# A decoder step on eight cores: gate products moved between value products, state increments behind a pair level, 44 tiles on VectorE, small loads later, a weight in four pieces, filler products

## Chip, cores and metric

The kernel runs as one program on the 8 cores of one Trainium2 chip, each core with its own 128 tokens of the prompt and its own sample. The metric is the device time of the slowest core, in microseconds.

## The reference

Two layers of a decoder trunk for a prompt of 1024 tokens and 8 samples of 8 tokens each, all in float32. Every sub-layer is normed and then shifted, scaled and gated by a vector that a condition `c` makes (`silu(c) @ ada_w + ada_b`, twelve chunks of 512 columns per layer). Only the first, even layer matters here:

```python
def hgrn2(q, f_logit, val, lb, S0):
    log_f = logaddexp(log(lb), log1p(-lb) + log_sigmoid(f_logit))   # decay of each key row
    k = (1 - lb) * sigmoid(-f_logit)
    # per chunk, b = cumsum(log_f):
    a = einsum(q, exp(b_t - b_s), k)              # pairs inside the chunk
    o = (q * exp(b)) @ S + a @ val
    S = exp(b_last) * S + (k * exp(b_last - b)).T @ val

def even_mixer(h, w_in, w_out, ...):
    q_a, f_a, i_a, g_a, q_b, k_b, v_b = split(h @ w_in)
    o_a, S_new = hgrn2(q_a, f_a, i_a, lb, S0)
    o_a = rms(o_a) * hg_g * silu(g_a)
    o_b = stick_breaking(q_b, k_b, v_b)           # attention, with paged keys for the samples
    return concat(o_a, o_b) @ w_out
```

Then come the MLP, the odd layer (pooling and convolution) and its MLP.

## The kernel before

**Tiling.** A core holds its inputs with the features on the partitions: 8 tiles of 128 features. Its own rows are in `HN` (264 columns: the chunk before its own, its own 128 tokens, 8 sample tokens), the 768 older rows in `HO`. The weights come through `core.stream`, a ring of 3 slots of 2 MB (`[128, 8 * 512]`); a slot is loaded once the TensorE product that follows its last use has signalled (`release`). `weight_uses` lists the uses in order, and each chunk takes the slot that comes free first. One slot is given to the tiles (below) for most of the even layer.

**Order of the even layer.** `JOBS` is the list of products of the projection: `ff` (the decay logits of the own rows, 4 products that take all of weight `f`), `q` (4), `is`, `i`, `is+`, `i` (values of the recurrence), `k` (4 times 3 pieces), `v` (7 products of 512 columns), `vs`, `v`, `vs+`, then `g` (4 gates) and `b` (4 queries). TensorE computes them in this order into two banks in turn (`job`), ScalarE copies each out (`s_ev`), and a product waits for the copy of the one two before it. Behind certain numbers of the list, `recurrence(n)` puts the work of the recurrence: turns of keys, the state increments (`increments`, after jobs 16 and 17), the eight levels of pair products (`pairs`, after jobs 13, 15, 17, 19, 21, 23, 25 and 26), the inner outputs (after 28). Everything else on ScalarE and VectorE has its place in such a hand-written order too. The last two jobs of each older chunk (`f`, `i`, from `LATE` on) are done inside the attention loop, in halves, behind the first score products (`fill`).

**A level of pairs** takes all four engines in turn: VectorE writes differences of log decays (`diff`), ScalarE exponentiates them (`level_exp`, at a fixed place behind a copy), VectorE multiplies keys and queries (`scaled`), TensorE multiplies them (`pairs`), VectorE copies them under a mask (`keep`). The product of level `l` waits for the copy of level `l - 1`.

**The conditioning.** Layer 0 needs its first four chunks at the very start (`ada0`, on TensorE: `product` for each, `copy` by ScalarE, `turn`, `finish` by VectorE). Of the others, 5 are multiplied on TensorE in the even layer (`ADA_EARLY`, each ahead of a job in `ADA_BEFORE`), 5 later, and 10 on VectorE as 40 tiles of 128 x 1024: `tiles(upto)` multiplies each with each of the two condition rows and sums (L1200, two instructions a tile). SyncE loads the tiles in 4 buffers inside one ring slot, each when the tile four before it is done. Once VectorE has finished all, it frees the slot, and the weight `i` of the older rows is loaded there.

**Start.** SyncE issues constants, own rows, the `ada` chunks, `f`, `q`, then the old rows in four parts (L512). ScalarE issues `c`, the vectors and five small loads (L849 to L853: page table, iota, attention bias, the two halves of `lower`, the lower bounds), then squares the own rows (L860); TensorE sums the squares. ScalarE modulates `h` tiles 0, 3 and 6, VectorE the rest. VectorE then waits for `lower` (`s_small`), computes the lower bounds with one exponential on ScalarE (L920, right behind the copy of `f` product 0), and adds the squares of the old rows (L1113), which ScalarE makes behind the copies of `f` 1 to 3. After `q` product 1 TensorE sums them over the partitions (L681).

## Time and profile before

| | us |
|---|---|
| median of 3 runs (877.74 to 881.7) | 877.98 |
| the profiled execution | 877.6 |
| its span, slowest core (0) | 875.8 |
| spans of all cores | 868.2 to 875.8 |
| TensorE busy | 807.8 (92%) |
| VectorE busy | 337.1 (38%) |
| ScalarE busy | 229.3 (26%) |
| mean granted TensorE clock, core 0 | 0.963 |

The span runs from the first to the last instruction of the program on a core. A share of 92% for TensorE is a mean over stages: from 300 us on it hardly stops, before that it does, and the rows further down are mostly from there. The granted clock is 1.00 at 2.4 GHz and 0.50 at 1.2 GHz; a value between is a stretch with both. The even layer's projections end, and the first attention scores begin, at 288 us.

### The profile page before, as it was taken

The page shows a single profiled execution, that of the slowest core. Times are in us where ns is not written, and L with a number is a line of the kernel's source. Part 1 is how long each engine was busy: PE and PEld are TensorE (multiplying, and loading weights), DVE is VectorE, ACT ScalarE, POOL GpSimd, SP SyncE. Part 2 cuts the span into 40 slices and gives each one's busy share as a digit, 9 for nine tenths or more (in the row PEclk, how much of TensorE's full clock was granted, in tenths as well). Part 3 has the DMA queues.
Part 4 walks back from the last instruction along what each step waited for, and adds up shares of the span by engine and source line. Part 5 has one row for each costly group of instructions (what it writes and reads, how often), then busy time and mean ns, then how long its engine had stood idle before and what let it go on. Part 6 is the DMA issues. An engine that isn't in the chain of part 4 may idle for free. (4 is left out here: it accounts for less than half of the span.)

```text
span 875.8 us, 11185 instructions; the slowest of 8 cores (868.2 to 875.8 us)
## 1 busy us (share of the span) xinstructions
PE 807.8 (92%) x4568; PEld 611.2 (70%) x4568; DVE 337.1 (38%) x750; ACT 229.3 (26%) x539; POOL 30.7 (4%) x46
## 2 busy tenths in 40 slices
PE   5499996998998899999998899999998999999996
PEld 3185663654538455555483669999996997899996
DVE  1178716766785233343355131110002892211001
ACT  3055300110021334334345142221102225211000
POOL 0000000000003000000012000000000060000000
PEclk9789996999898899999998999999999999999999
DMA  8979443546888800000203398566565366988850
GB/s 261 328 231 315 154 145 96 182 166 221 281 260 266 293 1 0 1 1 0 97 2 108 110 318 332 217 236 245 209 265 199 146 151 237 330 306 285 286 194 26
DMA packets 23523, 164.24 MB, mean 188 GB/s; under 512 B 6056, under 2 KB 7848, under 8 KB 15280
## 3 DMA queue, kind: packets, MB, share of 16 engines
q1 hardware_dynamic: 19600, 135.81, 45.4%
q10 hardware_dynamic: 2592, 23.51, 8.0%
q0 software_dynamic: 1280, 4.20, 1.6%
q8 instruction: 37, 0.61, 0.3%
q14 instruction: 14, 0.11, 0.1%
HBM read 161.69 MB, written 1.82 MB: 187 GB/s over the span
## 5 line engine op out<-in xcount | busy, mean ns | idle before, releaser
L587 PE MATMUL PS<-weights,even_h_old 128*128 128x512 f32 x288 | 133.8, 613 | 3.5 <-DMA weights<-in_even_in 3.5
L1513 PE MATMUL PS<-trunks_h,weights 128*128 128x166 f32 (+1 forms) x896 | 121.6, 294 | 4.8 <-ACT trunks_h L1555 4.4
L1513 PEld LDWEIGHTS PS<-trunks_h,weights 128*128 128x128 f32 x896 | 117.7, 190 | 8.9 <-issue 5.4
L587 PEld LDWEIGHTS PS<-weights,even_h_old 128*128 128x128 f32 x288 | 55.9, 197 | 69.7 <-issue 66.0
L1513 PE MATMUL PS<-trunks_hidden,weights 128*128 128x166 f32 (+1 forms) x768 | 99.7, 291 | 0.0
L1513 PEld LDWEIGHTS PS<-trunks_hidden,weights 128*128 128x128 f32 x768 | 99.1, 190 | 0.0
L589 PE MATMUL PS<-even_h_new,weights 128*128 128x166 f32 (+1 forms) x320 | 62.0, 357 | 6.8 <-DMA weights<-in_even_in 4.7
L589 PEld LDWEIGHTS PS<-even_h_new,weights 128*128 128x128 f32 x320 | 55.4, 204 | 13.1 <-DMA weights<-in_even_in 5.9
L1636 DVE TENSOR_TENSOR trunks_hidden<-trunks_hidden 128x166 f32<-128x166 f32 (+1 forms) x64 | 20.2, 316 | 111.3 <-ACT trunks_hidden L1578 111.3
L1263 DVE TENSOR_TENSOR even_z_then_w<-PS,even_biases 128x474 f32<-128x474 f32 (+1 forms) x24 | 14.3, 596 | 101.2 <-PE PS L700 101.2
L1200 DVE SCALAR_TENSOR_TENSOR even_ada_products<-weights,even_c_rows 128x1024 f32<-128x1024 f32 x40 | 48.7, 1217 | 7.2 <-DMA weights<-in_ada_tiles 7.2
L1200 DVE SCALAR_TENSOR_TENSOR weights<-weights,even_c_rows 128x1024 f32<-128x1024 f32 x40 | 48.7, 1219 | 0.0
L1572 ACT ACTIVATE trunks_squares<-PS 128x166 f32<-128x166 f32 (+1 forms) x32 | 9.6, 299 | 138.9 <-PE PS L1513 138.9
L1578 ACT ACTIVATE trunks_hidden<-PS 128x166 f32<-128x166 f32 (+1 forms) x64 | 19.0, 297 | 102.3 <-PE PS L1513 102.3
L1513 PE MATMUL PS<-trunks_h,trunks_weights_more 128*128 128x166 f32 (+1 forms) x320 | 43.2, 294 | 0.0
L589 PE MATMUL PS<-even_h_old,weights 128*128 128x384 f32 x128 | 43.0, 492 | 0.0
L1598 DVE TENSOR_TENSOR trunks_squares_sum<-trunks_squares_sum,trunks_squares 128x166 f32<-128x166 f32 (+1 forms) x20 | 6.3, 316 | 94.3 <-ACT trunks_squares L1572 94.3
L1513 PEld LDWEIGHTS PS<-trunks_h,trunks_weights_more 128*128 128x128 f32 x320 | 42.4, 190 | 0.0
L990 ACT ACTIVATE even_soft<-even_z_then_w 128x474 f32<-128x474 f32 (+1 forms) x24 | 13.3, 554 | 102.1 <-DVE even_z_then_w L1263 99.2
L240 PE MATMUL PS<-weights,c_silu 128*24 128x512 f32 x192 | 27.8, 703 | 12.3 <-DMA weights<-in_ada 12.2
L589 PEld LDWEIGHTS PS<-even_h_old,weights 128*128 128x128 f32 x128 | 24.2, 192 | 18.6 <-issue 3.1
L1513 PE MATMUL PS<-mixed,weights 128*128 128x166 f32 (+1 forms) x224 | 31.5, 303 | 3.9 <-PEq L135 3.0
(288 smaller groups left out, 977.2 us busy)
## 6 DMA issues: line engine op xcount, KB each, us to landing
weights<-in_w SPq DMA_DIRECT2D x24, 2048.0 KB, 9.9
weights<-in_ada_tiles SPq DMA_DIRECT2D x40, 512.0 KB, 4.7
trunks_weights_more<-in_w SPq DMA_DIRECT2D x8, 2048.0 KB, 9.7
weights<-in_ada SPq DMA_DIRECT2D x7, 2048.0 KB, 15.6
weights<-in_even_in ACTq DMA_DIRECT2D x6, 2048.0 KB, 12.1
weights<-in_ada ACTq DMA_DIRECT2D x5, 2048.0 KB, 10.2
weights<-in_even_in SPq DMA_DIRECT2D x3, 2048.0 KB, 11.0
weights<-in_even_out SPq DMA_DIRECT2D x2, 2048.0 KB, 9.2
```

Of the source, the lines that this page charges most:

```text
L240: m = pe.matmul(core.PS[r:r + 2 * GRP, self.bank, :], core.cz[:, k, 2 * GRP - 2 - 2 * g:4 * GRP - 2 - 2 * g], w[:, k * HALF:(k + 1) * HALF ...
L587: m = pe.matmul(bank, a(k), w[:, k * HALF:(k + 1) * HALF], start=(k == 0), stop=(k == KT - 1))
L589: m = pe.matmul(bank, w[:, k * HALF + a * P:k * HALF + (a + 1) * P], tokens(k, *b), start=(k == 0), stop=(k == KT - 1))
L990: act.activation(x, buf(zw, m), ACT.Abs).then_inc(s_aa, 1)
L1200: dve.scalar_tensor_tensor(out=to, in0=tile(i), scalar=1.0, in1=cs[:, r, :], op0=ALU.mult, op1=ALU.mult, accum_out=core.mod[:, at, r:r + 1 ...
L1263: dve.tensor_tensor(buf(zw, m), by_head(exponent(m)), biases[:, key_chunk(m), h[0]:h[-1] + 1].unsqueeze(2).to_broadcast([P, len(h), PW]), ...
L1513: m = pe.matmul(PS[:, n % BANKS, 0:N], a, b, start=(k == 0), stop=(k == len(pairs) - 1))
L1572: act.activation(sq[:, u, :], bank, ACT.Square).then_inc(s_sq[j], 1)
L1578: act.activation(HID[:, u, :], bank, ACT.Relu).then_inc(s_ev, 1)
L1598: dve.tensor_tensor(acc[:, :], sq[:, 0, :] if u == 1 else acc[:, :], sq[:, u, :], ALU.add).then_inc(s_acc[j], 1)
L1636: dve.tensor_tensor(HID[:, u, :], HID[:, u, :], HID[:, u, :], ALU.mult).then_inc(s_hid, 1)
```

## The change

- The four gate products `g` stand between value products 2 and 3, not behind all of them. With them moves the order in which `g`, `b` and the `ada` chunks are fetched and the slots they get.
- The three state increments on VectorE stand behind the masked copy, the scaling and the tiles of level 1, not ahead of them. Levels 6 and 7 are followed by two tiles each, not one.
- Chunk 2 of layer 1's conditioning is taken from TensorE and done on VectorE: 44 tiles, 4 `ada` chunks in the even layer. `ada.finish` stands behind all tiles, and a norm coefficient is made by the group that holds the later of its two chunks.
- The weight `f` of the own rows is loaded in four pieces of 512 KB, one for each `ff` product, each with its semaphore; the weight is laid out anew for this, and the old `f` products read it through a view of four runs.
- Filler products, whose result nobody reads: 7 after the second `ada` chunk, 7 after the third, 1 before the turn, 4 after it.
- The five small loads are issued by ScalarE behind `ada0.copy`; VectorE's row numbers, which need two of them, are computed behind the modulation.
- The old `i` weight is fetched by SyncE behind the last tile, not by ScalarE behind the last `b` product. ScalarE preloads the exponential's table before value product 3, not before `b`.

```diff
+    def fetch_parts(self, eng, name, sems):
+        chunk, i = {u[0]: u[1] for u in self.uses}[name], self.slot[name]
+        eng.wait_ge(self.s_used[i], self.turn[name])
+        for p, sem in enumerate(sems + [self.s_in[i]]):
+            part = slice(p * KT * P, (p + 1) * KT * P)
+            eng.dma_start(self.places[i][:, part], chunk[:, part]).then_inc(sem, 16)
...
-        if 2 * m_at in chunks:
+        if 2 * m_at + 1 in chunks:
...
-    + [("k", (p, b)) for p in range(HT) for b in range(3)] + [("v", j) for j in range(NCH - 1)] + [("vs", 0), ("v", NCH - 1), ("vs+", 0)] \
-    + [(t, p) for t in "gb" for p in range(HT)] + [(t, j) for j in PRE for t in "fi"]
+    + [("k", (p, b)) for p in range(HT) for b in range(3)] + [("v", j) for j in range(3)] + [("g", p) for p in range(HT)] \
+    + [("v", j) for j in range(3, NCH - 1)] + [("vs", 0), ("v", NCH - 1), ("vs+", 0)] + [("b", p) for p in range(HT)] + [(t, j) for j in PRE for t in "fi"]
...
-ADA_EARLY = range(2, 7)
-ADA_BEFORE = {JOBS[n]: [(1, c)] for n, c in zip((15, 18, 26, 28, 30), ADA_EARLY)}
-TILED = (range(4, 12), range(0, 2))
+ADA_EARLY = range(3, 7)
+ADA_BEFORE = {JOBS[n]: [(1, c)] for n, c in zip((15, 18, 21, 33), ADA_EARLY)}
+TILED = (range(4, 12), range(0, 3))
...
-            core.stream.load(sp, ("q", 0))
+            core.stream.load(sp, ("ada", 0, 3))
+            core.stream.fetch_parts(sp, ("f", 0), s_fp)
+            core.stream.fetch(sp, ("q", 0))
...
             load_tiles(len(TILES))
+            core.stream.fetch(sp, ("i", 1))
...
+            def keep_awake(n):
+                for _ in range(n):
+                    pe.matmul(PS[:, 0, 0:NEARLY], cols(core, "ones"), core.const[:, 0:NEARLY], start=True, stop=True)
             for g in range(4):
                 ada0.product(pe, g)
+                if g in (1, 2):
+                    keep_awake(7)
...
+            keep_awake(1)
             ada0.turn(pe)
+            keep_awake(4)
...
+                    elif t == "f":
+                        m = pe.matmul(bank.rearrange("p (q n) -> p q n", n=P), a(k),
+                                      w.rearrange("p (q k n) -> p k q n", q=HT, k=KT)[:, k], start=(k == 0), stop=(k == KT - 1))
+                    elif t == "ff":
+                        m = pe.matmul(bank, w[:, (a * KT + k) * P:(a * KT + k + 1) * P], tokens(k, *b), start=(k == 0),
+                                      stop=(k == KT - 1))
...
+                if n < HT - 1:
+                    pe.wait_ge(s_fp[n], 16)
+                    return core.stream.places[core.stream.slot[c]]
...
-            act.dma_start(core.row[:, :], core.ins["page_table"].to_broadcast([P, NPG])).then_inc(s_pg, 16)
-            act.dma_start(core.iota[:, :], core.ins["iota"]).then_inc(s_pg, 16)
-            act.dma_start(core.bias[:, :], core.ins["sb_bias"].to_broadcast([P, SBH])).then_inc(s_small, 16)
-            act.dma_start(lower[:, 0:HALF], core.ins["lb_row"].to_broadcast([P, HALF])).then_inc(s_small, 16)
-            act.dma_start(lower[:, HALF:LBW], core.ins["vectors"][:, VEC["lb"][0]:VEC["lb"][1]]).then_inc(s_small, 16)
...
             ada0.copy(act)
+            act.dma_start(core.row[:, :], core.ins["page_table"].to_broadcast([P, NPG])).then_inc(s_pg, 16)
+            act.dma_start(core.iota[:, :], core.ins["iota"]).then_inc(s_pg, 16)
+            act.dma_start(core.bias[:, :], core.ins["sb_bias"].to_broadcast([P, SBH])).then_inc(s_small, 16)
+            act.dma_start(lower[:, 0:HALF], core.ins["lb_row"].to_broadcast([P, HALF])).then_inc(s_small, 16)
+            act.dma_start(lower[:, HALF:LBW], core.ins["vectors"][:, VEC["lb"][0]:VEC["lb"][1]]).then_inc(s_small, 16)
...
-            FETCH = {8: ("k", 0), 12: chunk(0), 15: chunk(1), 18: ("v", 0), 24: chunk(2), 26: chunk(3), 28: chunk(4), 30: ("g", 0),
-                     34: ("b", 0), 38: ("f", 1)}
+            FETCH = {8: ("k", 0), 12: chunk(0), 15: chunk(1), 18: chunk(2), 21: ("v", 0), 24: ("g", 0), 31: chunk(3), 33: ("b", 0),
+                     38: ("f", 1)}
...
-            for c in range(3):
-                increment(c)
-            tiles(6)
             for l in range(1, LEVELS):
...
-                tiles(tiles.next + (2 if l <= 5 else 1))
+                tiles(tiles.next + 2)
+                if l == 1:
+                    for c in range(3):
+                        increment(c)
             tiles(32)
             finish_tiles(0, dve, mine)
-            ada.finish(dve, mine)
             tiles(len(TILES))
             finish_tiles(1, dve, mine)
+            ada.finish(dve, mine)
```

## Rows read from the trace of the kernel before

**Rows 1.** The page, its first line.
```profile
span 875.8 us, 11185 instructions; the slowest of 8 cores (868.2 to 875.8 us)
```
**Rows 2.** Stretches: length, busy us by engine, granted clock, DMA share, GB/s.
```profile
60.00:65.00 5.00, 5.00 (x33) 4.74 (x33) 4.58 (x5) 3.63 (x7) 0.00 (x0) 1.00 0.18 52
...
140.00:150.00 10.00, 10.00 (x42) 5.18 (x42) 6.79 (x15) 0.00 (x0) 0.00 (x0) 0.59 0.35 105
...
230.00:240.00 10.00, 10.00 (x23) 5.38 (x23) 4.46 (x9) 0.00 (x0) 0.00 (x0) 0.66 0.99 336
...
300.00:340.00 40.00, 40.00 (x130) 20.39 (x130) 16.11 (x26) 16.80 (x29) 0.00 (x0) 1.00 0.09 36
```
**Rows 3.** Waits of TensorE, 0 to 330 us: us in total, times, longest.
```profile
PE PS L240 <- DMA weights<-in_ada: 12.2, 5, 4.6
...
PE PS L606 <- DVE even_pairs L1176: 7.7, 1, 7.7
PE PS L589 <- DMA weights<-in_even_in: 4.7, 2, 3.8
```
**Rows 4.** TensorE's timeline: start, us, work [idle before it, and what ended that].
```profile
23.08 1.92 PE L240 MATMUL PS<-weights,c_silu 128*24 128x512 f32 x16 [0.99 <-DMA weights<-in_ada]
...
37.20 3.63 PE L240 MATMUL PS<-weights,c_silu 128*24 128x512 f32 x16 [4.64 <-DMA weights<-in_ada]
...
45.53 20.75 PE L589 MATMUL PS<-even_h_new,weights 128*128 128x264 f32 x96 [2.09 <-ACT even_h_new L875]
66.12 1.45 PE L681 MATMUL PS<-k_T,const 128*128 128x384 f32 x4
...
138.68 0.60 PE L606 MATMUL PS<-even_scratch 128*128 128x30 f32 x2 [7.71 <-DVE even_pairs L1176]
...
199.96 7.13 PE L587 MATMUL PS<-weights,even_h_old 128*128 128x512 f32 x16
...
232.13 9.45 PE L587 MATMUL PS<-weights,even_h_old 128*128 128x512 f32 x16
...
262.11 9.28 PE L589 MATMUL PS<-even_h_new,weights 128*128 128x166 f32 x64 [0.94 <-DMA weights<-in_even_in]
275.18 12.23 PE L589 MATMUL PS<-even_h_new,weights 128*128 128x166 f32 x64 [3.79 <-DMA weights<-in_even_in]
...
292.72 6.45 PE L587 MATMUL PS<-weights,even_h_old 128*128 128x512 f32 x8 [3.47 <-DMA weights<-in_even_in]
...
304.83 3.60 PE L587 MATMUL PS<-weights,even_h_old 128*128 128x512 f32 x8
```
**Rows 5.** ScalarE's timeline (ACTq: a load issued from its queue), 0 to 300 us.
```profile
1.65 0.45 ACTq L849 DMA_DIRECT2D row_numbers<-in_page_table  x1
...
5.00 0.68 ACTq L853 DMA_DIRECT2D even_lower<-in_vectors  x1
...
51.42 0.63 ACT L920 ACTIVATE v<-v 128x516 f32<-128x516 f32 x1
```
**Rows 6.** DMA issues, 0 to 60 us: KB each, us from issue to landing.
```profile
row_numbers<-in_page_table ACTq DMA_DIRECT2D x1, 4.0 KB, 14.8
...
even_lower<-in_vectors ACTq DMA_DIRECT2D x1, 2.0 KB, 37.7
```
**Rows 7.** VectorE's timeline, 0 to 330 us.
```profile
57.88 7.33 DVE L1113 TENSOR_TENSOR k_T<-k_T 128x768 f32<-128x768 f32 x7
...
131.08 0.69 DVE L1187 TENSOR_TENSOR even_sample_state<-even_sample_state,PS 128x512 f32<-128x512 f32 x1 [3.43 <-PE PS L630]
...
209.72 1.21 DVE L1200 SCALAR_TENSOR_TENSOR even_ada_products<-weights,even_c_rows 128x1024 f32<-128x1024 f32 x1
...
230.34 1.22 DVE L1200 SCALAR_TENSOR_TENSOR even_ada_products<-weights,even_c_rows 128x1024 f32<-128x1024 f32 x1
...
238.25 1.23 DVE L1200 SCALAR_TENSOR_TENSOR even_ada_products<-weights,even_c_rows 128x1024 f32<-128x1024 f32 x1 [5.54 <-DMA weights<-in_ada_tiles]
```
**Rows 8.** DMA issues, 226.7 to 227 us.
```profile
weights<-in_ada ACTq DMA_DIRECT2D x1, 2048.0 KB, 12.1
```

More of the change, by code:

```diff
@@ L397, in even_layer @@
         s_tused = [sem(f"ada_tile_used{i}") for i in range(TILE_BUFS)]
+        s_fp = [sem(f"f_columns_in{p}") for p in range(HT - 1)]
         s_crow, s_cs, s_row0 = sem("c_rows_mm"), sem("c_rows_out"), sem("ada_tile_row0")
@@ L966, in _ @@
                     ada.copy(act)
-                if JOBS[n] == ("b", 0):
+                if JOBS[n] == ("v", 3):
                     act.preload_act_table_set("natural_log_exp_and_others")
@@ L978, in _ @@
                     core.stream.fetch(act, FETCH[n])
-                if n == number["b", HT - 1]:
-                    core.stream.fetch(act, ("i", 1))
             def soft(m):
@@ L1073, in _ @@
             mine.step(dve.tensor_copy(core.X[:, :, :], HN[:, :, OWN - NOLD:NT - NOLD]))
-            dve.wait_ge(s_pg, 32)
-            dve.scalar_tensor_tensor(out=core.row[:, :], in0=core.row[:, :], scalar=float(PAGE), in1=core.iota[:, :],
-                                     op0=ALU.mult, op1=ALU.add).then_inc(s_pg, 16)
             dve.wait_ge(s_xrt, 1)
@@ L1093, in _ @@
                 m.then_inc(s_h_dve, 1)
+            dve.wait_ge(s_pg, 32)
+            dve.scalar_tensor_tensor(out=core.row[:, :], in0=core.row[:, :], scalar=float(PAGE), in1=core.iota[:, :],
+                                     op0=ALU.mult, op1=ALU.add).then_inc(s_pg, 16)
             dve.wait_ge(s_small, 48)
@@ L1955, in tall_chunks, with even_chunks @@
     return np.ascontiguousarray(w.reshape(FT, P, -1, P).transpose(2, 1, 0, 3).reshape(-1, P, FT * P))
+def even_chunks(w):
+    out = chunks(w)
+    f = out[1].reshape(P, KT, HT, P)
+    out[1] = f.transpose(0, 2, 1, 3).reshape(P, KT * HALF)
+    return out
 def ada_tiles(w):
@@ L1978 @@
         "vectors": vectors, "sb_bias": a["sb_bias"], "lb_row": a["hgrn_lb_logits"],
-        "ada": np.concatenate([chunks(w) for w in a["ada_w"]]), "even_in": chunks(a["even_w_in"][0]),
+        "ada": np.concatenate([chunks(w) for w in a["ada_w"]]), "even_in": even_chunks(a["even_w_in"][0]),
         "ada_tiles": ada_tiles(a["ada_w"]),
```

## The prediction

> **What bounds the kernel now.** The page first: the slowest core's span is 875.8 us [rows 1], the profiled execution took 877.6, the median of the runs shown is 877.98. The sum below is made against 877.6 (1.8 us around the span), 0.4 under the median. Then the table of stretches: from 300 us on TensorE is busy in every microsecond at a granted clock of 1.00 [rows 2], and what it waits for later is short. So whatever TensorE reaches earlier at 300 us is kept, and all that the change touches lies before that. In the waits of TensorE before 330 us [rows 3] the reader sees 12.2 us for weight chunks of the conditioning (`ada`), one wait of 7.7 us for VectorE's masked copy, and 4.7 us for weights of `even_in`. A wait is dear twice: after the 7.7 us the next ten microseconds have a clock of 0.59 [rows 2], and 230 to 240 us has 0.66 though TensorE was busy, so the value product after it takes 9.45 us where one at full clock takes 7.13 [rows 2, 4]. TensorE's timeline gives the points that I follow [rows 4]: the sum of squares of the old rows (job after `q` 1) at 66.12, the third pair level at 138.68, the first old `f` product at 292.72, the first old `i` product at 304.83.
>
> **Start-up, fillers.** The fourth `ada` chunk is multiplied at 37.20 in 3.63 us; the second took 1.92 at full clock [rows 4]. Fourteen filler products of 305 columns go into the two waits of over 4 us before chunks three and four. One is two passes of some 0.26 us (read off the passes of 264 and 512 columns), so seven take 3.6 us and fit. I take the full clock for chunk four (1.7 us saved) and for the turn behind it (0.9), and 1.2 us because 0.44 MB of small loads no longer share the engines up to there. The first `f` product could then begin some 3.8 us before its 45.53 [rows 4].
>
> **Start-up, small loads.** These are what I expect to go wrong. ScalarE issues five of them (page table, iota, bias and the two halves of `lower`) behind the `ada` copy instead of at 1.65 us. Issuing them took from 1.65 to 5.68, 4.0 us of ScalarE's queue [rows 5], and queued behind them is its modulation of `h` tile 0, for which TensorE waits. So the first `f` product begins 1.9 us earlier, not 3.8, at 43.6. Worse is their landing. Before, the page table landed 14.8 us after its issue at 1.65, the last of `lower` 37.7 us after 5.00 [rows 5, 6]: 16.4 and 42.7, so four loads of 128 rows took 26.3 us, 6.6 each, about what one 2 MB chunk takes on SyncE's queue (chunks two to four are taken up from 23.08 to 37.20, 7.1 each). I read this as one row of the small load going with one 16 KB row of a chunk. After the change they are issued from 38.6 to 42.6 and have 40 rows per engine. Beside them stand the last third of `f` (now 4 KB rows), `q` (8 rows of 16 KB per engine, to about 48.5) and the old rows (32 rows of 6 KB in 10 us). That takes 11, 8 and 21 small rows, and the last of `lower` lands at about 56.3.
>
> The Trainium skill ("DMA: Bandwidth & Descriptors", Queues, rings and completion order) says that each DMA engine takes turns between queues a whole packet at a time, 9 to 17 descriptors being typical. By that estimate the last small load would leave with the last old rows, at 58.5, and my sum would be 2 us higher; the trace has the same alternation but does not tell rows from packets.
>
> VectorE waits for these loads, then subtracts, ScalarE takes one exponential (0.8 and 0.63; it stands right behind the first `f` copy in its queue [rows 5]), VectorE needs 5.8 for `lower` and 7.3 for the sums of old squares [rows 7]: 14.6 us from landing to the last sum. ScalarE is held meanwhile, so the copies of `f` 1 to 3 are late and TensorE waits at `f` 3 (4 us), at `q` 1 and at the sum. That sum is reached at 56.3 + 14.6 = 71.0 in place of 66.1: **4.9 us lost**. Behind it everything keeps its order (the old rows are normed well before the first `k` product wants them), so all shifts by it. Bounds: loads at 50 or earlier, 1.5 to 3.6 us gained; at 59, 7.7 lost. `f` in four pieces gains nothing, since the chunk has landed whole by 42 and TensorE comes at 43.6; its new view in the old `f` products reads as many columns, 0 either way.
>
> **Increments behind a pair level.** Before, VectorE sat in the three increments until 131.8, then did two tiles, a difference and the masked copy, for which TensorE waited from 131.0 to 138.68 [rows 4, 7]. Now that copy comes before, while TensorE is in `k` (1,1). What is late next: VectorE's scaling of level 3 waits for an exponential on ScalarE behind the copy of `k` (1,1), then two tiles (4.6) stand in front of increment 0, and increment 2 on TensorE needs its bank. VectorE gets there at about 138, TensorE at 135.3: a wait of 2.7 instead of 7.7, **5.0 saved**. Pairs, chunk and the first of `k` behind the old wait ran 3.6 us longer than their like at full clock; at 2.7 us I count no loss of clock, **3.6 saved** (bound 0).
>
> **One chunk less on TensorE.** Its product goes: **1.9 saved** (1.92 [rows 4]). The first three of the four come where chunks came before, and are there in time.
>
> **Gates between values.** The `g` weight is fetched after the first value product and has 17 us to land: no wait (before 0.9). `b` is fetched after value product 5 and has some 17 us: no wait of 3.8 and no slow `b` products (12.23 against 9.28 for the same 64 passes of `g` [rows 4], 2.9). The wait of 2.0 for chunk 5 is gone, and with it I count the slow inner outputs and value product as gone (1.0 and 2.4). Together **13.1 saved**. New is the wait for the last chunk: it is fetched only after value product 3 (about 226), with one product of 7 us in front of it, and a chunk fetched amid the tile stream took 12.1 us [rows 8]: TensorE waits about 5.5, and by the two waits of 3.8 and 7.7 us before, which cost 2.9 and 3.6 in clock, 3.0 more: **8.5 lost** (bounds: 1 us of wait and no clock loss if it lands in 8 us; 6 and 4).
>
> **The end of the stretch.** The old `f` weight is fetched when `b` 0 is copied, about 270.5, and lands 12 us later; TensorE waits for it as before, 0.4 less. Four more tiles are 9.2 us of VectorE (nine took 209.72 to 230.34, 2.29 each [rows 7]), hidden behind TensorE unless VectorE is late. From 206, 28 tiles end at 270.1, the three finishing steps 2.0, and each weight chunk in the stream holds it up: 5.5 for the last `ada` chunk as before, and 3.7 for `b` (before 1.7 for `g`, with the finish hidden in it): 281.3. Then SyncE fetches the `i` weight, which lands at 292 to 295. TensorE wants it 12.1 us after the `f` product (304.83 less 292.72), at 294. So it just fits; ahead of it in SyncE's queue are only tiles.
>
> **Sum.** 4.9 - 5.0 - 3.6 - 1.9 - 13.1 + 8.5 - 0.4 = -10.6: 877.6 - 10.6 = **867.0 us**. Chance 0.45, with a range of its own of 862.5 to 871.
>
> **Rivals.** (a) *The small loads cost nothing*: served quicker than one for one, they land by 50. For it: they are 0.26 MB. Against it: 6.6 us for each before. The first sum is then reached at 62.5 to 64.6, not 71.0: 6.4 to 8.5 less, about **860**. 0.20. (b) *VectorE's tiles become the bound*: the old `f` weight is in the tile stream too and holds it up by another 5.5 [rows 7]. VectorE ends at 287, `i` lands at 297 to 300, TensorE loses 3 to 6: about **872**. It decides once VectorE ends after 284. 0.20. (c) *Slower, by the small loads*: each takes 6.6 us whatever the other queue carries, five of them from 39.9 to 72.6. Then the sum of squares comes at 87.2, 16.3 later: **883**. For it: the rate of rows 6. Against it: the engines are 0.18 busy from 60 to 65 us [rows 2], when nothing is left to take turns with. It turns the sum to slower by 0.5% from a landing at 71. 0.08. (d) *The fillers don't do what they are for*: at half clock seven take 7.3 us and delay chunks three and four, the `h` tiles come some 6 us later: about **873**. For it: the fourth chunk's 3.63 us now; against it: the second ran at 1.92. 0.05. The rest, 0.02, is in no case.
>
> **How the numbers follow.** The range reaches from (a) to (b): **859 to 875**. It leaves out (c) and the ends of (a), (b) and (d), some 0.2. A run of this kernel tells about 0.5%, 4.4 us, from no change: faster is under 873.6. That is the forecast, (a) and most of (b): 0.81; the same, from (b) and (d): 0.10; slower, from (c) and a rest: 0.09.
>
> **What would show it.** Chunk four's product at 1.9 us; the small loads landing near 56, a wait of TensorE at `f` 3 and the sum of old squares near 71; a wait near 3 us, not 7.7, ahead of the third pair level; a wait of about 5 us for an `ada` chunk near 235 and none for `g` or `b`; VectorE's last tile at about 281. The prediction is wrong if that sum stands before 65 or after 75, or if the first old `i` product waits for its weight.

## The result, and the profile after

The changed kernel takes 1.0068 times the time of the kernel before (95% interval 1.0045 to 1.0092): about **6 us slower**, where 10.6 us faster was predicted. The median of its 14 runs is 894.37 us, beside 878.11 for the kernel before; runs in which the throttle slowed one half of the chip lift this median and are left out of the ratio, and where such a run was profiled, the figures below name the cores that they are taken from. The profiled execution took 888.43 us.

The page of the changed kernel, its first line, and the spans and clocks of its cores:

```profile
span 886.7 us, 11256 instructions; the slowest of 8 cores (867.3 to 886.7 us)
```
```profile
core 1: 886.7 us, clock 0.969
...
core 3: 885.6 us, clock 0.961
...
core 5: 867.3 us, clock 0.976
```

The fastest core (867.3) is even a little below the fastest of before (868.2); the slowest is 10.9 above [rows 1]. The metric takes the slowest.

Waits of TensorE, 0 to 330 us, core 1 (answers to [rows 3]):

```profile
PE PS L611 <- ACT even_f L1005: 10.7, 1, 10.7
...
PE PS L248 <- DMA weights<-in_ada: 7.6, 2, 6.1
PE PS L614 <- DMA weights<-in_even_in: 5.1, 1, 5.1
PE PS L657 <- DVE even_states L1218: 2.8, 1, 2.8
PE PS L608 <- DMA weights<-in_even_in: 2.6, 1, 2.6
```

The 7.7 us at the pairs are now 2.8 (L657), as predicted, and the waits for `g` and `b` are gone. Two entries are new and large: 10.7 us in the `ff` products (L611) for a copy by ScalarE, and 5.1 us for the old `i` weight (L614). The 6.1 us for a chunk (L248) are the wait ahead of the last chunk, which I had expected. TensorE's timeline, core 1 (answers to [rows 4]):

```profile
35.22 1.92 PE L248 MATMUL PS<-weights,c_silu 128*24 128x512 f32 x16
...
41.19 10.92 PE L611 MATMUL PS<-even_h_new,weights 128*128 128x264 f32 x48
62.78 5.74 PE L611 MATMUL PS<-even_h_new,weights 128*128 128x264 f32 x16 [10.68 <-ACT even_f L1005]
...
75.59 1.61 PE L711 MATMUL PS<-k_T,const 128*128 128x384 f32 x4 [1.91 <-DVE k_T L1141]
...
246.77 3.63 PE L248 MATMUL PS<-weights,c_silu 128*24 128x512 f32 x16 [6.13 <-DMA weights<-in_ada]
...
289.08 5.13 PE L608 MATMUL PS<-weights,even_h_old 128*128 128x512 f32 x8 [2.60 <-DMA weights<-in_even_in]
...
307.76 6.02 PE L614 MATMUL PS<-weights,even_h_old 128*128 128x512 f32 x8 [5.12 <-DMA weights<-in_even_in]
```

The first `ff` product starts 4.3 us earlier than before, yet the sum of the old squares (L711) comes at 75.59 in place of 66.12. Why, the two other engines show. ScalarE and then VectorE, core 1 (answers to [rows 5, 7]):

```profile
37.21 0.34 ACTq L895 DMA_DIRECT2D row_numbers<-in_page_table  x1
...
39.39 0.67 ACTq L899 DMA_DIRECT2D even_lower<-in_vectors  x1
...
45.02 0.39 ACT L1005 ACTIVATE even_f<-PS 128x264 f32<-128x264 f32 x1 [2.43 <-PE PS L611]
61.73 0.63 ACT L950 ACTIVATE v<-v 128x516 f32<-128x516 f32 x1 [16.32 <-DVE v L1124]
62.27 0.37 ACT L1005 ACTIVATE even_f<-PS 128x264 f32<-128x264 f32 x1
```
```profile
61.00 0.69 DVE L1124 TENSOR_TENSOR v<-even_lower 128x516 f32<-128x516 f32 x1 [9.91 <-DMA even_lower<-in_vectors]
...
68.19 7.34 DVE L1141 TENSOR_TENSOR k_T<-k_T 128x768 f32<-128x768 f32 x7
...
284.87 1.22 DVE L1228 SCALAR_TENSOR_TENSOR weights<-weights,even_c_rows 128x1024 f32<-128x1024 f32 x1
289.39 1.22 DVE L1228 SCALAR_TENSOR_TENSOR even_ada_products<-weights,even_c_rows 128x1024 f32<-128x1024 f32 x1 [3.29 <-DMA weights<-in_ada_tiles]
...
295.16 0.06 DVE L1263 MEMSET even_ada_products<- 128x1 f32 x1
```

ScalarE copies `f` 0 at 45.02 and then stands 16.32 us at the exponential of the lower bound, which waits for VectorE, which waits for the last small load. The copies of `f` 1 to 3 and the squares of the old rows are queued behind it. And VectorE ends its tile stream at 295.16; the old `i` weight, fetched behind that mark, is there at 307.7.

The means over all eight cores, read from the timelines of each, say where the time goes; e10 and e13 are two experiments of below:

| start of, us | before | changed | e10 | e13 |
|---|---|---|---|---|
| first `ff` product | 44.8 | 41.6 | 42.9 | 43.0 |
| sum of old squares | 65.5 | 75.8 | 64.2 | 64.3 |
| third pair level | 137.8 | 143.6 | 131.9 | 131.8 |
| first scores | 286.2 | 286.1 | 274.5 | 266.6 |
| VectorE's end of tiles | 274.3 | 292.4 | 282.2 | 274.7 |
| first old `i` product | 301.8 | 303.5 | 290.9 | 283.8 |
| end | 873.4 | 877.5 | 862.5 | 858.2 |

By these the changed kernel loses 10.3 us up to the sum, wins 4.5 from there to the third pair level and 5.9 from there to the scores, loses 1.8 from the scores to the old `i` product, and 2.4 behind it.

### The profile page after: what moved, and what is told of

It reads as the page before. It is cut to its first block and busy times, and to the rows that moved or that the text cites. A ratio compares the mean times of both kernels' runs of the same rounds, so it can differ in the third digit from the quotient of the medians.

```text
span 886.7 us, 11256 instructions; the slowest of 8 cores (867.3 to 886.7 us)
## 1 busy us (share of the span) xinstructions
PE 810.0 (91%) x4590; PEld 614.7 (69%) x4590; DVE 346.5 (39%) x765; ACT 228.8 (26%) x539; POOL 31.7 (4%) x46
## 5 line engine op out<-in xcount | busy, mean ns | idle before, releaser
L614 PE MATMUL PS<-weights,even_h_old 128*128 128x512 f32 x192 | 87.9, 608 | 5.1 <-DMA weights<-in_even_in 5.1
L614 PEld LDWEIGHTS PS<-weights,even_h_old 128*128 128x128 f32 x192 | 37.0, 196 | 50.3 <-issue 44.4
L1228 DVE SCALAR_TENSOR_TENSOR even_ada_products<-weights,even_c_rows 128x1024 f32<-128x1024 f32 x44 | 53.6, 1218 | 14.7 <-DMA weights<-in_ada_tiles 14.7
L1228 DVE SCALAR_TENSOR_TENSOR weights<-weights,even_c_rows 128x1024 f32<-128x1024 f32 x44 | 53.7, 1219 | 0.0
L616 PE MATMUL PS<-even_h_new,weights 128*128 128x166 f32 (+1 forms) x256 | 45.1, 335 | 0.4 <-ACT even_f L1005 0.4
L616 PEld LDWEIGHTS PS<-even_h_new,weights 128*128 128x128 f32 x256 | 40.9, 197 | 4.0 <-issue 0.9
L616 PEld LDWEIGHTS PS<-even_h_old,weights 128*128 128x128 f32 x128 | 23.9, 190 | 19.1 <-issue 3.7
## 6 DMA issues: line engine op xcount, KB each, us to landing
weights<-in_w SPq DMA_DIRECT2D x24, 2048.0 KB, 10.1
```

Of the source, the lines that this page charges most:

```text
L614: m = pe.matmul(bank, a(k), w[:, k * HALF:(k + 1) * HALF], start=(k == 0), stop=(k == KT - 1))
L616: m = pe.matmul(bank, w[:, k * HALF + a * P:k * HALF + (a + 1) * P], tokens(k, *b), start=(k == 0), stop=(k == KT - 1))
L1228: dve.scalar_tensor_tensor(out=to, in0=tile(i), scalar=1.0, in1=cs[:, r, :], op0=ALU.mult, op1=ALU.mult, accum_out=core.mod[:, at, r:r + 1 ...
```

## The experiments

Ratios are against the kernel before, timed on the same chip as the experiment; e1 to e4, e9 to e12 and e13 to e15 are three such groups. e5 to e8 gave no ratio, and three of them (e5, e6, e8) were repeated as e10, e12 and e11. A difference of two ratios is turned into time at 881 us, the median of the kernel before in these groups.

**e1: the small loads back at the start, in the changed kernel.**

Only the first of the five moved lines is shown; VectorE's row numbers go back too.

```diff
             act.dma_start(core.vec[:, :], core.ins["vectors"]).then_inc(s_vec, 16)
+            act.dma_start(core.row[:, :], core.ins["page_table"].to_broadcast([P, NPG])).then_inc(s_pg, 16)
...
             ada0.copy(act)
-            act.dma_start(core.row[:, :], core.ins["page_table"].to_broadcast([P, NPG])).then_inc(s_pg, 16)
```

> The changed kernel with one part undone: the five small loads of ScalarE's queue and the row-number operation on VectorE stand where they stood before the change. Theory 1 (the place of the small loads costs about 10 us at the start and that is the whole miss): the sum of the old squares comes at 64 to 67 us in place of 75.6, and nearly all of it reaches the end: 8 to 10 us below the changed kernel, ratio to the kernel before 0.994 to 0.998. Theory 2 (VectorE's 44 tiles and the fetch of the old i weight behind them hold the end of the product stage, whatever the start does): VectorE's last tile moves by the 4 to 5 us that its own start moves, the first old i product by no more, and the time falls by 4 us or less: ratio 1.001 to 1.004.

Ratio 0.9925 (0.9897 to 0.9952). The sum of the old squares stands at 63.8 to 65.6 on all cores. Against the changed kernel this is 0.0143 of 881 us, 12.6 us: theory 1 holds, with more than the 10 us at the start. It is not the whole miss, though: e1 is 6.6 us below the kernel before, and the forecast was 10.6 with a loss of 4.9 at the start already in it. TensorE's waits, core 1, 0 to 330 us:

```profile
PE PS L248 <- DMA weights<-in_ada: 10.0, 3, 6.9
PE PS L614 <- DMA weights<-in_even_in: 5.2, 1, 5.2
PE PS L608 <- DMA weights<-in_even_in: 3.5, 1, 3.5
```

The 10.7 us are gone; the 5.2 for the `i` weight stay, and it lands at 296.3, as TensorE starts on it.

**e2: the small loads late, in the kernel before.** The same edit the other way round: the `+` and `-` of e1 exchanged.

> The kernel before with this part alone: the five small loads issued behind ScalarE's copy of the chunk sums, the row-number operation behind the modulation. Theory 1: the sum of the old squares comes at 75 to 76 us in place of 66, and the time rises by 7 to 10 us: ratio 1.008 to 1.011. The rival that I predicted with (a loss of 4.9 us at the sum, 71.0): ratio 1.005 to 1.006. If waits further on absorb the delay (the 7.7 us at the increments is a wait for VectorE, which starts late as well, so I do not expect it): ratio below 1.003.

Ratio 1.0108 (1.0073 to 1.0143), 9.5 us slower, with the sum at 74.6 to 78.1 (mean 76.3, before 65.5). Nothing further on absorbs it. This one part is enough to turn the kernel before slower, and without it (e1) the changed kernel is faster: it explains the sign of the result.

**e3: the changed kernel with its late small loads, but what waits for them moved behind the old squares.** First ScalarE's exponential, then VectorE's sums of the old squares, which now stand ahead of the wait for the row numbers and for `lower`.

```diff
-                if t == -8:
-                    act.wait_ge(s_lb0, 1)
-                    act.activation(fl_lb[:, 1, :], fl_lb[:, 0, :], ACT.Exp).then_inc(s_lbx, 1)
...
                 if t == -4:
+                    act.wait_ge(s_lb0, 1)
+                    act.activation(fl_lb[:, 1, :], fl_lb[:, 0, :], ACT.Exp).then_inc(s_lbx, 1)
...
+            for k in range(1, KT):
+                dve.wait_ge(s_osq, k + 1)
...
```

> The changed kernel with its late small loads, but what consumes them moved: the exponential of the lower bound on ScalarE stands behind the squares of the old rows, and VectorE's lower bound arithmetic (with the row-number operation) behind the adding of these squares. Theory 1a (the loss is the order: in-order ScalarE and VectorE stand at a wait for the last small load while the old rows lie ready): the sum of the old squares comes at 63 to 66 us while the first f product stays at 41, and the time is that of the kernel with early small loads or 1 to 3 us less. Theory 1b (the loss is the DMA queues: the small loads push the old rows back): the last old rows still land at 58 to 61, the sum comes at 70 or later, and less than half of the 10 us is got back. Theory 2: the same small step as it expects of the kernel with early small loads.

Ratio 0.9976 (0.994 to 1.0013). The sum comes at 63.9 to 68.0 (mean 65.7, e1 64.4): the order of two in-order engines made nearly all of the loss at the sum, not the bandwidth (1a). A rest may be the DMA queues: the last old rows land at 60.8 to 65.1, in e1 at 60.6 to 61.7. But in time 4.5 us are missing to e1, which neither 1a nor 1b said. VectorE's timeline, core 5:

```profile
65.95 2.02 DVE L1122 TENSOR_TENSOR k_T<-k_T 128x768 f32<-128x768 f32 x2 [1.61 <-ACT k_T L913]
...
69.36 3.38 DVE L1130 RECIPROCAL v<-v 128x516 f32<-128x516 f32 x1 [0.70 <-ACT v L956]
...
75.15 7.04 DVE L1143 TENSOR_TENSOR even_h_old<-even_h_old,k_T 128x768 f32<-128x768 f32 x8
```

The arithmetic (67.9 to 75.1) now stands in front of the scaling of the old rows, and the first `k` product starts at 90.3 to 95.8, in e1 at 86.7 to 88.3. That fits the missing 4.5 us; no run moved the arithmetic behind the scaling as well.

**e4: the increments behind a pair level, in the kernel before** (40 tiles as before).

```diff
-            for c in range(3):
-                increment(c)
-            tiles(6)
...
-                tiles(tiles.next + (2 if l <= 5 else 1))
+                tiles(tiles.next + 2)
+                if l == 1:
+                    for c in range(3):
+                        increment(c)
```

> The kernel before with this part alone: the three increments of the state stand behind the second level of pairs on VectorE with its two tiles, 40 tiles in all as before. The wait of TensorE ahead of the third increment falls from 7.7 us to about 3, as it did in the changed kernel. If what lies behind keeps it: 5 to 8 us less, ratio 0.991 to 0.995. If VectorE's tile stream takes it back (its tiles pushed later by the earlier pair work) or the clock gives it back: ratio 0.997 or more.

Ratio 0.9963 (0.994 to 0.9986), 3.3 us. From the sum to the third pair level it takes 67.5 us in place of 72.4 (means of cores 0 to 3), so the wait's 5 us are there; from that level to the scores 148.0 in place of 147.9: the 3.6 us of clock that I booked behind the wait came to nothing. The ratio lies between my two expectations.

**e5, e10: e1 with the old `i` weight in quarters**, each fetched when its tile buffer is free. TensorE waits for all four semaphores ahead of the first old `i` product.

```diff
-            core.stream.fetch(sp, ("i", 1))
+            for b in range(TILE_BUFS):
+                sp.wait_ge(s_tused[b], len(TILES) // TILE_BUFS)
+                part = slice(b * D, (b + 1) * D)
+                sp.dma_start(core.stream.places[slot][:, part], chunk[:, part]).then_inc(
+                    s_iq[b] if b < TILE_BUFS - 1 else core.stream.s_in[slot], 16)
```

> The changed kernel with the small loads back at the start (as in the first experiment), and the old i weight fetched in four quarters, each as soon as the tile buffer that holds its place has had its last tile, instead of whole behind VectorE's last tile and sums. Theory 2 (with the start repaired, the end of the tile stream with the whole transfer behind it is what the end of the product stage waits for; the first experiment had VectorE done at 279 to 286 us and the weight 10 to 13 us later, at the very moment of the first old i product): three quarters leave up to 7 us earlier, the last one is a quarter as long, the weight is complete some 7 us earlier, and the time falls by 4 to 8 us against the first experiment: ratio to the kernel before 0.984 to 0.988. The rival (the old f weight, for which TensorE also waits, or TensorE's own work is next within 2 us): ratio 0.990 or more.

> The kernel of the fifth experiment again, since no ratio came out there. Its profile there showed the weight landing before TensorE asks for it, no wait ahead of the first old i product, and undisturbed cores at 852 to 865 us where the first experiment has 859 to 874. If the wait for the i weight was what was left of the miss behind the start: ratio 0.984 to 0.989. If the old f weight or the throttle takes its place: 0.990 to 0.993.

e10: ratio 0.9884 (0.9845 to 0.9923). No core waits for the `i` weight at its first old product any more (in e1 up to 5.2 us). Against e1 the ratio is 3.6 us lower, but the two intervals overlap and the groups differ: the wait is shown to be gone, its price is not clear of noise.

**e6, e12: 44 tiles, in the kernel before.** With them come, as in the changed kernel, the fetch of the old `i` weight by SyncE behind the last tile, two tiles behind each level, and `ada.finish` behind all tiles; the fetch of the fifth early chunk goes.

```diff
-ADA_EARLY = range(2, 7)
-ADA_BEFORE = {JOBS[n]: [(1, c)] for n, c in zip((15, 18, 26, 28, 30), ADA_EARLY)}
-TILED = (range(4, 12), range(0, 2))
+ADA_EARLY = range(3, 7)
+ADA_BEFORE = {JOBS[n]: [(1, c)] for n, c in zip((15, 18, 26, 30), ADA_EARLY)}
+TILED = (range(4, 12), range(0, 3))
```

> The kernel before with 44 tiles on VectorE alone: chunk 2 of the second layer leaves TensorE, chunks 3 to 6 keep the places 15, 18, 26 and 30, the order of the products stays, the old i weight goes out behind the last tile. By the terms of my sum this takes from TensorE the 1.9 us of one chunk and most of the 3.8 us wait ahead of one of the later chunks, ratio 0.993 to 0.996, if the old i weight does not hold it back. The rival: VectorE ends its tiles at 281 to 285 us in place of 271 to 279 and the weight lands 12 us behind, at 294 to 298, less than 5 us before what the kernel before has: ratio 0.996 to 1.000.

> The kernel of the sixth experiment again, since no ratio came out there (kernel before, 44 tiles on VectorE, order kept). Its undisturbed cores ended at 859 to 869 us against 868 to 876 before: ratio 0.992 to 0.995. If this comes out, and the gates between the values need no more than what the first experiment has, the move of one chunk to VectorE is the larger part of what the change gains behind its start.

e12: ratio 0.9992 (0.9964 to 1.002): nothing, against my expectation. Yet the cores gain on the mean: the mean of the eight spans, over the runs that make the ratio, is 869.0 us beside 872.7, but the slowest core stays where it was (878.3 beside 878.9), and the metric takes the slowest. In the profiled execution the first scores come 2.3 us earlier by the mean, but on core 0 TensorE then waits 6.0 us for the old `f` weight, where the kernel before waits 3.5 [rows 4]:

```profile
PE PS L590 <- DMA weights<-in_even_in: 6.4, 2, 5.0
PE PS L588 <- DMA weights<-in_even_in: 6.0, 1, 6.0
```

**e7: the new order of products alone, in the kernel before.**

```diff
-ADA_BEFORE = {JOBS[n]: [(1, c)] for n, c in zip((15, 18, 26, 28, 30), ADA_EARLY)}
+ADA_BEFORE = {JOBS[n]: [(1, c)] for n, c in zip((15, 18, 21, 33, 36), ADA_EARLY)}
```

`JOBS` is that of the changed kernel, and the fetches follow it.

> The kernel before with the new order of products alone (gate products between value products) and still 40 tiles, so that two chunks instead of one have to pass through the place that the gate weight leaves. The waits for the g and b weights and the slow products behind them go (13.1 us in my sum), and two waits for the last two chunks and one for the b weight come in, of some 5 us each by the one that the changed kernel shows, with their clock loss: ratio 0.998 to 1.006. If the order alone is worth what I took it for, with a single chunk wait as the changed kernel has: ratio 0.990 to 0.994.

No ratio. On core 2 of its profile (span 874.3, clock 0.963) the wait for `b` is 6.4 us, for a chunk 3.7, for the old `f` weight 2.9: 13.0 us in all, where core 2 of the kernel before waits 11.5 for weights from 150 us on. The waits moved and did not shrink; what that costs in time is not shown by this run.

**e15: e1 with the old order of products.** `JOBS` and the fetches are those of the kernel before, with four early chunks.

```diff
-ADA_BEFORE = {JOBS[n]: [(1, c)] for n, c in zip((15, 18, 21, 33), ADA_EARLY)}
+ADA_BEFORE = {JOBS[n]: [(1, c)] for n, c in zip((15, 18, 26, 30), ADA_EARLY)}
```

> The kernel of the first experiment (changed kernel, small loads at the start) with the order of the products of before: all value products, then all gate products, the four early chunks at 15, 18, 26 and 30. It keeps 44 tiles, the increments behind the second level, the f weight in four parts and the fillers. If the new order is worth its terms in my sum (waits for the g and b weights, slow products, against the new chunk wait: 4.6 us less with it, most of which the first experiment shows): ratio 0.997 to 0.999 against the first experiment's 0.9925. If the order gives nothing because VectorE's end and the old i weight hold the stage anyway: 0.991 to 0.994.

Ratio 0.9873 (0.9838 to 0.9908), not above e1 but 4.6 us below it, and below both of my expectations; the intervals just overlap. So the new order is worth nothing here, and may cost something. By the means TensorE reaches the scores at 281.0, where e1 (cores 0 to 3) has 274.3, but the first old `i` product at 292.3, where e1 has 294.0. The waits, core 4, 100 to 330 us:

```profile
PE PS L616 <- DMA weights<-in_even_in: 10.4, 2, 8.1
PE PS L657 <- DVE even_states L1218: 2.8, 1, 2.8
```

This core pays 10.4 us for `g` and `b`, then none for the old `f` weight, which was fetched long before, and 0.2 for `i`. On the other cores the wait for `f` is at most 0.6 us (in e1 1.9 to 3.8); for `i` cores 3 and 7 still wait 3.1 and 1.7.

**e8, e11: e1 without the fillers.**

```diff
-                if g in (1, 2):
-                    keep_awake(7)
...
-            keep_awake(1)
             ada0.turn(pe)
-            keep_awake(4)
```

> The changed kernel with the small loads at the start and without the filler products (the f weight still in four parts). If the fillers hold the clock: the fourth chunk's product takes 3.5 us in place of 1.9 and the first f products run at half clock, the first f product comes 1 to 3 us later and the time is 1 to 3 us above the first experiment: ratio 0.994 to 0.996. If the start is set by the weights' landing alone: 0.9925 as in the first experiment, within 0.2%.

> The kernel of the eighth experiment again, since no ratio came out there (changed kernel, small loads at the start, no fillers). Its profile had the first f product 1.7 us later and the sum of the old squares about 0.7 us later than the first experiment, so: ratio 0.993 to 0.995, 0.5 to 2 us above the first experiment.

e11: ratio 0.9967 (0.9938 to 0.9996), 3.7 us above e1, more than the 0.5 to 2 that I expected, and the intervals overlap. The fourth chunk's product on core 0 of e11, and on core 1 of e1:

```profile
37.12 3.62 PE L248 MATMUL PS<-weights,c_silu 128*24 128x512 f32 x16 [3.79 <-DMA weights<-in_ada]
```
```profile
37.78 1.92 PE L248 MATMUL PS<-weights,c_silu 128*24 128x512 f32 x16 [1.04 <-DMA weights<-in_ada]
```

The first `ff` product comes at 45.3 in place of 42.8 by the mean. So the fillers do what I took them to do, and rival (d) falls.

**e9: e10 with two fetches one product sooner.**

```diff
-            FETCH = {8: ("k", 0), 12: chunk(0), 15: chunk(1), 18: chunk(2), 21: ("v", 0), 24: ("g", 0), 31: chunk(3), 33: ("b", 0),
-                     38: ("f", 1)}
+            FETCH = {8: ("k", 0), 12: chunk(0), 15: chunk(1), 18: chunk(2), 21: ("v", 0), 24: ("g", 0), 30: chunk(3), 33: ("b", 0),
+                     37: ("f", 1)}
```

> The kernel of the fifth experiment (small loads at the start, old i weight in quarters) with two fetches of ScalarE issued one product sooner: the last ada chunk behind product 30 and the old f weight behind product 37. The waits for these two, 4 to 7 us and 2 to 3.5 us in the fifth experiment, should each fall by a product's 2 us or so: 2 to 4 us less than the fifth experiment, if the transfers start when they are issued. If other transfers in the queue set their landing, no difference (within 1 us).

Ratio 0.9919 (0.9887 to 0.995), no gain, where I expected 2 to 4 us. Yet TensorE reaches the scores 7.8 us sooner by the means. TensorE's waits, core 6, 100 to 330 us:

```profile
PE PS L749 <- DVE even_soft L1311: 13.0, 1, 13.0
...
PE PS L615 <- DMA weights<-in_even_in: 2.1, 1, 2.1
...
PE PS L248 <- DMA weights<-in_ada: 0.2, 1, 0.2
```

The chunk's wait fell from up to 7.1 us to 0.2, which is more than I expected, since the product that the fetch no longer waits for is a value product of 7.1 us and not one of 2. But a wait of 13.0 us for VectorE's first attention step took its place (9.6 to 13.5 over the cores): VectorE is still at its tiles until 286.1 on this core.

**e13, e14: e9 and e10 with 40 tiles on VectorE, so with and without the sooner fetches.** Chunk 6 goes to TensorE's group in the first trunk, chunks 2 to 5 stay early.

```diff
-ADA_EARLY = range(3, 7)
-TILED = (range(4, 12), range(0, 3))
-ADA_TRUNK = (range(7, 10), range(10, 12))
+ADA_EARLY = range(2, 6)
+TILED = (range(4, 12), range(0, 2))
+ADA_TRUNK = (range(6, 10), range(10, 12))
```

> The kernel of the ninth experiment (small loads at the start, old i weight in quarters, two fetches one product sooner) with 40 tiles on VectorE again: four early chunks on TensorE as before, and chunk 6, which the 44 tiles had made room for, moved to the group that TensorE makes in the first trunk. Theory V (VectorE's stream is the floor: in the ninth experiment TensorE reached the attention 6 to 10 us sooner and then stood 10 to 13 us for VectorE's first attention step behind its last tile): four tiles less let VectorE end 8 to 10 us sooner, TensorE's wait falls by as much, and the trunk pays 2 to 4 us for the chunk: 5 to 8 us less than the ninth experiment, ratio 0.982 to 0.987. The rival (the trunk's weight stream cannot take one more chunk, or another wait follows): 0.990 or more.

> The same with 40 tiles, but the two fetches where the change has them (the kernel of the tenth experiment with 40 tiles). By theory V, VectorE is not what ends this stage in the tenth experiment but TensorE with its waits of 5 us for the last early chunk and 3 us for the old f weight, so fewer tiles give little and the trunk's chunk costs 2 to 4 us: ratio 0.986 to 0.992, at or above the tenth experiment's 0.988.

e13: ratio **0.9771** (0.974 to 0.9802), 20 us below the kernel before, the best of all and more than I expected. e14: 0.9866 (0.9836 to 0.9897), as e10. TensorE's waits of e13, core 6, its slowest (865.7 us):

```profile
PE PS L749 <- DVE even_soft L1311: 5.9, 1, 5.9
...
PE PS L615 <- DMA weights<-in_even_in: 1.6, 1, 1.6
```

Four ratios bear theory V out: with 44 tiles the sooner fetches give nothing (0.9884 to 0.9919), with 40 they give 8.4 us (0.9866 to 0.9771, intervals apart); without them four tiles less give nothing (0.9884 to 0.9866), with them 13 us. Two engines end this stage almost together, and only both shortened move it. Even in e13 TensorE waits for VectorE there, 1.3 to 5.9 us on six of the eight cores.

## Why the prediction was wrong

**The step that failed first: "the last of `lower` lands at about 56.3".** It landed at 61.0 (core 1), and everything behind it went as I had worked it out: 61.0 + 14.6 is 75.6, and the sum came at 75.59. The term was 4.9 us and measured 10.3 by the mean over the cores; e2 gives it a price of 9.5 us in the time of the kernel before, and e1 one of 12.6 in the changed kernel. With it came one of the signs that I had named for being wrong, a sum after 75. The issues of the changed kernel, core 1 (KB each, us from issue to landing):

```profile
even_h_old<-in_x_old SPq DMA_DIRECT2D x1, 768.0 KB, 14.0
even_h_old<-in_x_old SPq DMA_DIRECT2D x1, 768.0 KB, 15.9
even_h_old<-in_x_old SPq DMA_DIRECT2D x1, 768.0 KB, 22.2
...
row_numbers<-in_page_table ACTq DMA_DIRECT2D x1, 4.0 KB, 10.6
iota<-in_iota ACTq DMA_DIRECT2D x1, 4.0 KB, 13.3
sb_bias<-in_sb_bias ACTq DMA_DIRECT2D x1, 4.0 KB, 15.4
...
even_lower<-in_vectors ACTq DMA_DIRECT2D x1, 2.0 KB, 21.6
```

With their issue times (old rows from 36.66 to 38.56, small loads from 37.21 to 39.39) the small loads land at 47.8, 50.8, 53.5, 58.6 and 61.0, and SyncE's five loads, `q` and the old rows, at 47.4, 50.6, 53.3, 58.3 and 60.8: each small load lands 0.2 to 0.4 us behind one load of the other queue. All ten have 128 rows.

The premise that one small row goes with one big row was right. The profile counts the packets of each queue, and here a packet is a row; a few are the 4 bytes that tell a semaphore. ScalarE's queue is q10, SyncE's q1. The kernel before, core 0, 9 to 14 us, page table beside a chunk; then the changed kernel, core 1, 37 to 41 us, 42 to 45 us and 47 to 53 us:

```profile
q1 hardware_dynamic: 99, 1.59, 97.2%
q10 hardware_dynamic: 98, 0.00, 1.1%
```
```profile
q1 hardware_dynamic: 325, 1.39, 104.8%
q10 hardware_dynamic: 1, 0.00, 0.0%
...
q1 hardware_dynamic: 65, 1.06, 96.1%
q10 hardware_dynamic: 63, 0.00, 1.2%
...
q1 hardware_dynamic: 310, 1.69, 91.7%
q10 hardware_dynamic: 311, 0.06, 4.9%
```

Two other things in the count were wrong. I let 11 of the 40 small rows per engine go beside the last third of `f`; up to 41 us one row went on all engines together, though the page table was issued at 37.21. Its first row moved 3.6 us after the issue, and on all cores this took 3.6 to 4.2 us. So all 40 rows had to go beside the 8 rows of `q` and the 32 of the old rows, and the last one went with the last old row: 2.2 of the 4.7 us, by my own 58.5 for that row. And the old rows, row for row with the small ones, took 13.4 us behind `q` (47.4 to 60.8), where I counted 10 and the kernel before took 10.3 (50.1 to 60.4): with `q` 1.1 us sooner than I had it, this makes the other 2.3; the last small row came 0.2 behind.

The rule of the Trainium skill that I cited ("DMA: Bandwidth & Descriptors", Queues, rings and completion order) speaks of turns of a whole packet, typically 9 to 17 descriptors. It gave the right partner for the last small load, but not its mechanism here: the 128 rows of the page table are spread over 40.8 to 47 us, one for one with those of `q`, and are not gone in one turn. I had written that the trace does not tell rows from packets; the counts above do. Rival (c), 72.6, was not it either.

**Start-up, fillers: right.** Chunk four took 1.92 us and the first `ff` product came at 41.6 by the mean, earlier than my 43.6; 1.1 of the 2.0 us is that issuing the five loads took 2.9 us of ScalarE, not 4.0. Nothing of it was kept, since the loads set the end of the start.

**Increments: the wait right, its clock wrong.** 2.8 us for 2.7, and 4.5 us less from the sum to the third level, for 5.0. Of the 3.6 us of clock behind it next to nothing came: from the third level to the fourth the changed kernel takes 18.6 us where before took 19.1 (means), and e4 has none of it at the scores. A wait of 2.8 us leaves nearly as much low clock behind it as one of 7.7. The ten microseconds behind each wait, the kernel before (core 0), then the changed kernel (core 1); the clock is the third figure from the end:

```profile
138.68:148.68 10.00, 10.00 (x43) 5.48 (x44) 8.06 (x16) 0.30 (x2) 0.00 (x0) 0.53 0.42 135
```
```profile
143.33:153.33 10.00, 10.00 (x51) 5.76 (x52) 3.98 (x9) 0.00 (x0) 0.00 (x0) 0.66 0.19 54
```

Over the cores the granted clock stays at 0.50 behind the wait for 6.7 to 10.0 us before (mean 8.8) and for 6.8 to 10.2 us after the change (mean 7.6). That is 1.2 us less at half clock, so 0.6 us of work, beside the 0.5 measured; core 0, from which I took the 3.6, had 9.4 us of it, more than the mean.

**One chunk less, gates between values, the new chunk wait: -6.5 by my terms, -10.1 with the clock behind the third level; measured -5.9** from there to the scores. So without the clock term these together were nearly right up to that point. The wait for the last chunk was 6.1 us on core 1 (5.5 predicted; 3.8 to 6.1 over the cores). But e15 shows that the order gave nothing at the end: what it saves at `g` and `b` is paid again at the old `f` weight, fetched with `b` in the way, and at the old `i`. I had followed the waits only up to the scores.

**The end of the stretch: rival (b) came true.** VectorE ended at 288.5 to 297.2, not 281. The stream started later, by the 10.3 us of the start where I had counted 4.9, and its stalls beside weight loads were 5.5, 5.6 and 3.3 us on core 1, where I had 5.5 and 3.7: the third is the one that rival (b) had put down to the old `f` weight. The `i` weight was waited for by 3.0 to 5.1 us on four cores, the other sign that I had named for being wrong. I had put the point at 284; e1, without the start's loss, still ends at 278 to 286 on cores 0 to 5 and waits up to 5.2 us.

**The miss as a whole** is 16.6 us, from 10.6 faster to 6.0 slower. The start makes 7.7 of it (4.9 in the sum, 12.6 by e1). The rest, 8.9, is what lies behind: with the start repaired my terms give 15.5 us, and e1 gives 6.6. What I can name for it is the 3.6 of clock, the order's gain of 4.6 in my sum (e15: none) and the wait for the `i` weight (e10: 3.6 us, not clear of noise). These overlap, and no experiment splits the 8.9 among them.

What stays open: from the first old `i` product to the end the changed kernel takes 566.9 to 579.4 us, depending on the core, before 569.4 to 574.5. Cores 0 and 1 wait 8.2 and 8.5 us for VectorE in the sample sums where the others wait 2.4. No experiment repeated that (the largest is 5.0, on one core each of e1 and e11), the kernel before has 4.9 on one core, and no cause was shown. It lifts the profiled span more than the ratio.

## What to carry to other kernels

Moving a load is moving every instruction that waits for it: before small loads are put behind a big transfer, find their first consumer on each in-order engine and what is queued behind it, and count their rows, not their bytes: here one small row went with each big row, from some 4 us after the issue on. When two engines end a stage within a few microseconds of each other, an edit that helps one of them measures as nothing; try the pair before discarding either. Follow a saved wait until the next shared point (here the first attention step and the old `i` product), since each weight that is fetched sooner pushes another one later.

## What the runs showed of the hardware

- Two queues shared the DMA engines row for row, whatever a row's length: 310 packets on one queue beside 311 on the other in 6 us, with rows of 6 KB beside rows of 32 bytes and of 2 KB, and 65 beside 63 in 3 us with rows of 16 KB. So a load of 2 to 256 KB took 10.6 to 21.6 us from issue to landing, as each was paired with a load of 768 or 2048 KB that has as many rows.
- The first row of a small load moved 3.6 to 4.2 us after its issue on ScalarE's queue, beside a busy queue of SyncE.
- Where a fetch stands in the issuing engine's order can be worth a whole product: one place sooner took a chunk's wait from between 3.9 and 7.1 us (e10) to at most 0.6 on every core (e9).
- A wait of TensorE costs clock behind it, but not in proportion to its length: behind 10.7 us sixteen passes of 264 columns took 5.74 us, at 10.92 for 48 ahead of it; behind the wait at the third level the clock stayed at 0.50 for 8.8 us after 7.7 us of wait and for 7.6 us after 2.8, by the mean over the cores.
